# Moving a weight split ahead of a copy on ScalarE, and one block's finish ahead of another block's addition on VectorE

### What is the reference?

```python
def hybrid_layer(x, pre_g, w_in, ln_g, ln_b, w_s, b_s, sinks, rel_bias, w_out, post_g):
    h = rms_norm(x, pre_g)                        # x: (1, 4096, 1024)
    a_uv, a_z, q, k, v, b_z = jnp.split(h @ w_in, splits, axis=-1)
    u, vv = jnp.split(jax.nn.gelu(a_uv), 2, axis=-1)
    y_a = chunked_spatial_gating(u, vv, ln_g, ln_b, w_s, b_s) * jax.nn.silu(a_z)
    y_b = sliding_window_sink_attention(q, k, v, sinks, rel_bias) * jax.nn.silu(b_z)
    y = jnp.concatenate([y_a, y_b], axis=-1) @ w_out          # 1024 x 1024
    return x + rms_norm(y, post_g)
```

### What does the change do?

Two lists of operations are reordered; no operation is added or removed. On ScalarE both halves of `split_w(4)` stand behind `split_w(2)` and ahead of both copies of P1 + P6, where they stood behind the second copy. On VectorE `sum_y(3)` stands behind the gain of piece 2, and `finish(1)` ahead of `sum_y(4)`, the last addition (block 3's left half).

```diff
--- before.py
+++ after.py
@@ -1200,8 +1200,8 @@
             copy_p7(1)
             split_w(2)
             copy_p1_6(0)
+            split_w(4)
             copy_p1_6(1)
-            split_w(4)
             split_w(3)
             square_y(0)
             load_root_table()
@@ -1712,11 +1712,11 @@
             gain_y(0)
             sum_squares(1)
             gain_y(1)
-            sum_y(3)
             sum_squares(2)
             gain_y(2)
+            sum_y(3)
+            finish(1)
             sum_y(4)
-            finish(1)
             finish(3)
             finish(0)
             sum_squares(6)
```

### What does the profiler show before the change?

How to read it: one execution, slowest core, us unless ns; L and a number is a source line. 1 busy time by engine, 2 the same in 40 slices (tenths; PEclk the granted TensorE clock), 3 DMA queues, 4 the chain that set the end, 5 groups by cost and what they waited for, 6 DMA issues and landing times.

```text
span 201.3 us, 2731 instructions; the slowest of 8 cores (200.0 to 201.3 us)
## 1 busy us (share of the span) xinstructions
PE 193.1 (96%) x962; PEld 161.1 (80%) x962; DVE 166.0 (83%) x276; ACT 128.8 (64%) x235; POOL 50.2 (25%) x47
## 2 busy tenths in 40 slices
PE   7999999999999999999999999999999999999950
PEld 6788888888888888887888788878888888888840
DVE  0639959889987998798489988996999699598993
ACT  3459563828999739971999293496648756782330
POOL 1003000003930670060117982847300000000000
PEclk9999999999999999999999999999999999999995
DMA  4889799299976689999780300999500656720264
GB/s 124 220 261 324 208 311 357 73 279 301 140 117 198 148 240 103 103 105 110 176 258 16 104 0 9 238 302 298 199 0 12 199 149 184 202 90 0 79 219 124
DMA packets 18061, 33.12 MB, mean 165 GB/s; under 512 B 1456, under 2 KB 4592, under 8 KB 18048
## 3 DMA queue, kind: packets, MB, share of 16 engines
q1 hardware_dynamic: 16416, 29.80, 52.2%
q0 software_dynamic: 1344, 2.70, 11.4%
q10 hardware_dynamic: 288, 0.46, 0.6%
HBM read 30.33 MB, written 6.82 MB: 185 GB/s over the span
## 4 chain that ended last, share of the span: by engine, by line
PE 92%; DVE 4%; issue 2%; DVEq 0%; POOL 0%; POOLq 0%
PE proj_a L633 22%; PE proj_b L633 22%; PE wide L841 14%; PE wide L697 6%; PE wide L761 4%; PE pv L799 4%; PE pv L700 3%; PE proj_b L641 2%; PE proj_a L697 2%; PE wide L700 2%; PE wide L677 2%; PE wide L627 2%; PE pv L633 1%; PE pv L627 1%; PE proj_b L841 1%
## 5 line engine op out<-in xcount | busy, mean ns | idle before, releaser
L633 PE MATMUL proj_b<-ring,xt 128*128 128x512 f32 x144 | 35.5, 393 | 0.0
L633 PE MATMUL proj_a<-ring,xt 128*128 128x512 f32 x144 | 34.9, 392 | 0.0
L633 PEld LDWEIGHTS proj_a<-ring,xt 128*128 128x128 f32 x144 | 26.7, 188 | 5.4
L633 PEld LDWEIGHTS proj_b<-ring,xt 128*128 128x128 f32 x144 | 26.5, 188 | 5.3
L548 POOL TENSOR_SCALAR_AFFINE_SELECT probs_t<-probs_t 128x512 fp32r<-128x512 f32 x16 | 15.6, 993 | 36.6 <-ACT probs_t L907 33.2
L1301 DVE TENSOR_TENSOR ring<-ring_raw,ring 128x1024 fp32r<-128x1024 f32 x16 | 20.1, 1276 | 1.1 <-ACT ring L907 1.0
L907 ACT ACTIVATE ring<-ring_raw 128x1024 fp32r<-128x1024 f32 x16 | 16.1, 1048 | 0.1
L697 PE MATMUL wide<-xt,wq 128*128 128x512 f32 x54 | 15.3, 392 | 0.0
L633 PE MATMUL proj_a<-xt,ring 128*128 128x512 f32 x48 | 12.7, 396 | 0.0
L999 ACT ACTIVATE probs<-probs,row 128x128 f32<-128x128 f32 x32 | 12.4, 387 | 0.0
L841 PE MATMUL wide<-wo,factor 128*128 128x512 f32 x40 | 11.9, 391 | 0.0
(11 more groups left out here) (210 smaller groups left out, 450.5 us busy)
## 6 DMA issues: line engine op xcount, KB each, us to landing
ring_raw<-in_w_in SPq DMA_DIRECT2D x16, 512.0 KB, 7.0
wo_raw<-in_w_out SPq DMA_DIRECT2D x5, 1024.0 KB, 6.9
wq_raw<-in_w_in SPq DMA_DIRECT2D x6, 384.0 KB, 9.4
xt_raw<-in_x_turned SPq DMA_DIRECT2D x7, 320.0 KB, 8.3
w_sum<-in_w_out SPq DMA_DIRECT2D x2, 1024.0 KB, 18.1
w_sum<-in_w_out POOLq DMA_DIRECT2D x2, 1024.0 KB, 23.5
wo_raw<-w_sum SPq DMA_DIRECT2D x2, 1024.0 KB, 10.8
xs<-in_x_rows SPq DMA_DIRECT2D x2, 512.0 KB, 11.2
```

Source lines behind the costliest of these rows:

```text
L633: ins = pe.matmul(target, stationary(part), moving(w), start=(first and part == 0 and w == 0), stop=(last and part == 1))
```

### How long did it take before?

| | before |
|---|---|
| median of 3 runs | 203.32 us |
| profiled execution | 203.62 us |
| span of its slowest core (core 5) | 201.3 us |
| spans of the 8 cores | 200.0 to 201.3 us |
| mean granted clock of TensorE | 0.988 to 0.997 |
| TensorE matmul, busy | 193.1 us (96%) |
| VectorE, busy | 166.0 us (83%) |
| ScalarE, busy | 128.8 us (64%) |
| chain that ended last | PE 92%, DVE 4%, issue 2% |

### Faster or slower?

Change in run time: +0.49%.

The changed kernel takes 204.19 us (median of 6, 203.97 to 204.63) against 203.31 us before, ratio 1.0049 (95% interval 1.0039 to 1.0060, or 0.8 to 1.2 us). The medians differ by 0.88 us, the means of the same six times (204.25 and 203.27 us) by 0.99 us.

What follows compares the result with a forecast made beforehand. The prediction took TensorE to bound this stretch up to about 186 us and VectorE from there to the end. Its terms, 0.85 us (finish) and 0.15 us (split), sum to 1.0 us, giving 204.3 us, range 203.8 to 204.8.

Steps and rivals of the forecast that it cites:

- The overlap: VectorE, block 3's finish: its wait for the last addition's square counted as 1.45 us less the addition's own 0.6, 0.85 us later.
- The finish: VectorE: block 1's finish can begin only at 186.01 us, block 3's near 190.2 instead of 189.36, 0.85 us later.
- The split on ScalarE: ScalarE: first copy of P1 + P6 moves from 169.74 to about 171.7; TensorE's P5 loses 0.15 to 0.3 us.
- VectorE gets weight 4 sooner and gains nothing: VectorE: high part comes about 2 us sooner, but it still waits at 177.90 for TensorE's P5; nothing gained.
- The other side: VectorE: both round trips to ScalarE stay hidden, only the idle 0.81 us falls away, 202.5 us; chance of faster 0.03.

### Why was the prediction right, and the step that wasn't?

The main cause, outright: VectorE's new order puts each of two additions (`sum_y(3)` and `sum_y(4)`) right ahead of the finish that needs the square of its result. The round trip to ScalarE takes 1.47 us from the start of the addition to the start of the finish, and VectorE is idle for 0.79 us of it both times. The old order had one wait of 0.81 us, for TensorE, at `sum_y(4)`. Two waits for one make 0.79 + 0.79 - 0.81 = 0.77 us, and at each place where VectorE waits it also loses the overlap with which it otherwise starts the next instruction (told under "The overlap"), 0.07 to 0.09 us, once more than before. That makes 0.84 to 0.86 us, and block 3's finish begins 0.86 us later; the kernel takes 0.88 us more by the medians. With VectorE's new order alone block 3's finish was as late as with both moves. With `sum_y(3)` put back early the first wait fell to 0.13 us and the delay to 0.20 us, and with `sum_y(4)` moved into block 1's finish the second wait and the loss were gone.

- *The finish (right, in mechanism and size).* The forecast was that block 1's finish starts at 186.01 us instead of 186.67, 0.66 us sooner, that the addition behind it then exposes the round trip, and that block 3's finish comes 0.85 us later. Measured from the addition of piece 1 (`sum_y(1)`): 0.63 us sooner and 0.86 us later. With the last addition moved in among block 1's instructions, so that two output additions run during the round trip, the kernel took 203.36 us, ratio 1.0002 to before.
- *The overlap.* An addition of 128x512 lasts 0.68 to 0.69 us in the rows, but the next instruction starts 0.61 us after it when nothing holds it back, so a bare wait costs 1.47 - 0.61 = 0.86 us and not the 0.79 that the idle column gives. The forecast had this right, as it took 0.6 us for the addition and not its 0.69 us. The Trainium skill (VectorE: DVE Perf Modes, Two Vector instructions with no wait between them) says that a held instruction starts only when every earlier one has finished; held there means by the group of 32 partitions in which its inputs or output start, and not by a wait for another engine. An instruction that isn't held may by that rule start before, and the 0.61 us agrees. That a wait for ScalarE loses this overlap is read from the rows here alone.
- *The hand-over itself is short.* The square starts 0.03 us after the addition's end (184.97 to 185.00), and the finish 0.04 us after the accumulator's read (185.72 to 185.76). What fills the trip is the addition, the square and the read, not the semaphores. The Trainium skill (Perfetto Trace Analysis, the part on DVE and Act engine instructions) says that the end in a profile is where the last write is acknowledged and the semaphore is pushed, and the start is where the instruction begins to execute. So the 0.03 and 0.04 us hold the semaphore's way and whatever the other engine does before its start; the rows don't separate the two.
- *The split on ScalarE (the failed step, a misreading of the diff).* The forecast moved the split ahead of both copies of P1 + P6, so that TensorE's P5 would wait for the first copy and lose 0.15 us or more. The split goes between the two copies. There ScalarE was idle (2.12 us between them before), the second copy starts when TensorE's P6 ends as it did, and TensorE's P5 starts 5.47 us after P6 both before (166.79 to 172.26) and after (166.51 to 171.98), on every core within 0.01 us. So the term is 0 and the forecast sum is 0.85 us instead of 1.0 us. The times can't tell the two apart, as the interval of the measured ratio, 0.8 to 1.2 us, holds both; the rows do. With the split moved alone the kernel took 203.15 us beside 202.99 us in single executions, and VectorE's stretch was as long as before to 0.01 us. What the split would cost ahead of both copies no run shows.
- *VectorE gets weight 4 sooner and gains nothing (right).* It subtracted the low part 6.19 us ahead of piece 1's addition instead of 3.86 us, and then waited for TensorE: 2.03 us instead of 0.30 us at that addition, and 0.51 us instead of none at the one before.
- *The other side (both round trips hidden).* The case was priced at 202.5 us and given 3 in 100, because VectorE was said to have nothing to put into the trips. It doesn't happen by this order, but VectorE has such work: the sum and gain of piece 2 for the first trip, two output additions for the second. With both in place the kernel took 202.87 us, ratio 0.9980 to before (0.9967 to 0.9993). The price was too low because it let the whole 0.81 us through. A wait of 0.14 us stayed ahead of block 1's finish, so block 3's finish came 0.67 us sooner, and 0.20 us of that ran into ScalarE's last square, which waits for TensorE's last product.

### What carries over to other kernels?

When one engine makes a value, a second reduces it and the first consumes the result, count the round trip from start to start (here 1.47 us) and look at what stands between the two in the first engine's list; what is moved away from there is paid for (here 0.66 us, by which the one addition put back early shortened the first wait). Removing a visible wait is only worth it if the new order doesn't bare such a trip: here 0.81 us of waiting for TensorE was traded for two waits of 0.79 us, while cutting the finish ahead of its two output additions hides the second trip and adds no work. A producer that gets its input sooner gains nothing as long as its list meets a later wait for the bounding engine, as here, where a high part that came 2.3 us sooner only made the waits for TensorE longer (0.51 and 2.03 us instead of 0.30 us).

### What did the runs show of the hardware?

VectorE's stretch repeats closely: in the changed kernel it took 12.31 or 12.32 us from the addition of piece 1 to block 3's finish on each of the 8 cores. With VectorE's new order alone it took the same on all 8, though the mean granted clock of TensorE was 0.85 on four of them; in this stretch itself the clock was at 1.00 on those too (198 to 210 us), so the stretch says nothing of the clock. An earlier one does: from 40 to 170 us the granted clock was 0.81 on core 0 and 1.00 on core 5, and VectorE's eight operations of 128x512 on `probs` (L1403) took 692 ns each on both, so the lower granted clock of TensorE didn't lengthen these instructions of VectorE.

An interval between two instructions of VectorE thus settled differences of 0.2 us. A single time of the whole kernel can't, as it moves by 0.5 to 1.0 us from run to run: 202.99 to 203.53 us before, 203.97 to 204.63 us after, and 203.20 to 204.21 us with the last addition inside the finish.
